# Leaving out ten matrix products on constants ahead of the first product on data

## The diff under test

The ten products on `ones`, the wait for the memset ahead of them on TensorE, and their count are left out. The memset stays. Later waits on the same semaphore (`consts_set` at 2, ahead of the second block) stay too.

```diff
 X_GROUPS = ((1, 2), (2, 4), (4, 8), (8, 12), (12, KT))
-WARM_UP = 10
...
-            pe.wait_ge(consts_set, 1)
-            for _ in range(WARM_UP):
-                pe.matmul(ps[:, 2 * NT - 1, 0:P], ones[:, :], ones[:, :], start=True, stop=True)
-
             for k in range(KT):
                 c = k // CK
                 pe.wait_ge(x_lo_ready, k + 1)
```

## What the kernel has to compute

```python
for l in range(DEPTH):                       # DEPTH = 1
    h = _rmsnorm(x, norm_mix[l])
    proj = jnp.einsum('bsd,de->bse', h, w_in[l])         # 2048 x 4096
    b, c, xt, v = ...                                     # four parts of 1024
    y_conv = _short_conv_mixer(b, c, xt, conv_w[l])
    y_pool = _pool_mixer(v, pool_w[l], pool_scale[l])
    y = jnp.concatenate([y_conv, y_pool], axis=-1)
    x = x + jnp.einsum('bse,ed->bsd', y, w_out[l])        # 2048 x 2048
    h = _rmsnorm(x, norm_mlp[l])
    u = jax.nn.relu(jnp.einsum('bsd,df->bsf', h, w_up[l]))   # 2048 x 8192
    x = x + jnp.einsum('bsf,fd->bsd', u * u, w_down[l])      # 8192 x 2048
return _rmsnorm(x, norm_final)
```

## Baseline

| what | value |
|---|---|
| median of 3 runs | 950.07 us (949.92 to 950.45) |
| the profiled execution's own time | 950.1 us |
| its span | 948.2 us |
| TensorE products (PE) busy | 938.6 us, 99% |
| VectorE (DVE) busy | 772.2 us, 81% |
| ScalarE (ACT) busy | 549.2 us, 58% |
| granted TensorE clock, 0 to 80 us | 1.00 in every stretch |
| TensorE idle until its first product | 1.0 us |
| first piece of `w_hi` by ScalarE | 4.52 to 5.13 us |
| first activation's low part by VectorE | 4.65 to 5.13 us |
| last product on TensorE | ends at 939.9 us |

### Its profile

One profiled execution on the slowest core, in us unless ns is written; L12 is line 12 of the kernel. 1 busy time (PEld: TensorE's weight loads), 2 busy tenths in 40 slices (PEclk: granted clock), 3 DMA queues, 4 the chain that ended last, 5 costly groups with the idle time before them and its releaser, 6 DMA issues.

```text
span 948.2 us, 11965 instructions
## 1 busy us (share of the span) xinstructions
PE 938.6 (99%) x4880; PEld 808.0 (85%) x4880; DVE 772.2 (81%) x647; ACT 549.2 (58%) x445; POOL 59.6 (6%) x76
## 2 busy tenths in 40 slices
PE   9999999999999999999999999999999999999996
PEld 8888888888888888888888888888888888888885
DVE  7697776988866798798788879878877987887897
ACT  7744335655644656575575557557565755746565
POOL 0000000100000101010000101000010100001000
PEclk9999999999999999999999999999999999999999
DMA  9966452899856999999999999999999999999972
GB/s 333 418 229 224 176 198 101 251 284 298 281 213 228 275 289 334 333 275 355 281 314 299 295 357 271 321 286 311 298 297 361 267 316 288 312 300 298 340 188 89
DMA packets 39653, 265.12 MB, mean 280 GB/s; under 512 B 4401, under 2 KB 4785, under 8 KB 8369
## 3 DMA queue, kind: packets, MB, share of 16 engines
q1 hardware_dynamic: 29376, 191.62, 50.5%
q0 software_dynamic: 9792, 71.31, 38.0%
q10 hardware_dynamic: 432, 1.46, 0.4%
HBM read 262.28 MB, written 2.10 MB: 279 GB/s over the span
## 4 chain that ended last, share of the span: by engine, by line
PE 98%; DMA 1%; DVE 0%; issue 0%; SPq 0%; ACT 0%; DVEq 0%
PE ps L512 37%; PE ps L515 19%; PE ps L765 10%; PE ps L763 10%; PE ps L769 10%; PE ps L675 3%; PE ps L681 2%; PE ps L654 1%; PE ps L656 1%; PE ps L806 1%; PE ps L660 1%; PE ps L812 1%; DMA w_raw<-w_stream 1%; PE ps L537 0%; PE ps L582 0%; DVE x L1775 0%
## 5 line engine op out<-in xcount | busy, mean ns | idle before, releaser
L512 PE MATMUL ps<-act_a,w_hi 128*128 128x512 f32 x1536 | 367.5, 390 | 0.3 <-ACT w_hi L897 0.3
L1446 DVE TENSOR_TENSOR w_lo<-w_raw,w_hi 128x2048 fp32r<-128x2048 f32 x144 | 328.7, 2286 | 10.5 <-ACT w_hi L961 9.2
L512 PEld LDWEIGHTS ps<-act_a,w_hi 128*128 128x128 f32 x1536 | 285.0, 188 | 57.4 <-issue 0.5
L961 ACT ACTIVATE w_hi<-w_raw 128x2048 fp32r<-128x2048 f32 x144 | 274.5, 1912 | 87.4 <-PE ps L769 39.0
L515 PEld LDWEIGHTS ps<-act_a,w_lo 128*128 128x128 f32 x1536 | 198.4, 191 | 8.4
L515 PE MATMUL ps<-act_a,w_lo 128*128 128x256 f32 x1536 | 201.3, 283 | 0.0
L765 PE MATMUL ps<-w_hi,act_b 128*128 128x512 f32 x420 | 164.2, 391 | 0.0
L763 PE MATMUL ps<-w_hi,act_b 128*128 128x512 f32 x420 | 164.0, 390 | 0.0
L961 ACT ACTIVATE w_hi<-mix_mem 128x2048 fp32r<-128x2048 f32 x51 | 97.6, 1913 | 110.4 <-PE ps L515 87.2
L1446 DVE TENSOR_TENSOR w_lo<-mix_mem,w_hi 128x2048 fp32r<-128x2048 f32 x51 | 116.8, 2290 | 51.9 <-ACT w_hi L961 51.5
L769 PE MATMUL ps<-w_lo,act_b 128*128 128x512 f32 x420 | 112.2, 389 | 0.0
(11 more groups left out here) (122 smaller groups left out, 546.6 us busy)
## 6 DMA issues: line engine op xcount, KB each, us to landing
w_raw<-w_stream SPq DMA_DIRECT2D x106, 1024.0 KB, 8.6
w_raw<-w_quads SPq DMA_DIRECT2D x49, 1024.0 KB, 9.8
mix_mem<-w_quads POOLq DMA_DIRECT2D x45, 1024.0 KB, 11.7
mix_mem<-w_quads SPq DMA_DIRECT2D x15, 1024.0 KB, 7.9
w_raw<-w_quads POOLq DMA_DIRECT2D x15, 1024.0 KB, 12.6
mix_mem<-w_stream POOLq DMA_DIRECT2D x6, 1024.0 KB, 9.3
w_raw<-w_stream SPq DMA_DIRECT2D x16, 256.0 KB, 7.3
x<-x_rows SPq DMA_DIRECT2D x2, 1024.0 KB, 16.4
```

The source lines that it names most:

```text
L512: return pe.matmul(ps[:, bank, :], weights_hi, act, start=first, stop=False)
L961: act.activation(w_hi[:, g % 4, :], raw, ACT.Copy).then_inc(hi_ready, inc)
L1446: dve.tensor_tensor(out=w_lo[:, g % 4, :], in0=raw, in1=w_hi[:, g % 4, :].bitcast(F32), op=ALU.subtract).then_inc(lo_ready, inc)
```

## Measured

The edit hardly moved the run time (+0.14%).

Over 22 runs of each kernel on the same chips, the changed kernel takes 951.78 us (950.66 to 952.31) and the one before 950.41 us (949.80 to 950.82). The difference of the medians is +1.37 us; the ratio is 1.0014, interval 1.0008 to 1.0020: slower by a seventh of a per cent. The profiled execution took 951.79 us, with a span of 950.0 us against 948.2 us. TensorE's products are busy for 935.2 us instead of 938.6 us. (The forecast of 951.5 us was +1.4 us on the 950.07 us of the three runs before.)

A forecast was written before the change was run, and what follows sets the result against it. TensorE was taken to bound the kernel almost throughout. Start at 5.15 us, two steps of 2.8 us and half of 4.3 us end at 10.1 us, against 8.68: 950.07+1.4 = 951.5 us, range 950.4 to 953.2 us.

The forecast's parts named there:

- the loss reaches the end whole: TensorE, from the first block to the end: everything behind the third step starts some 1.4 us later too.
- the ten products delayed nothing: Kernel start, 1.00 to 5.60 us: the constant products do not delay the first product on data; at most 0.15 us gained.
- the clock follows TensorE's own work: Kernel start: TensorE's clock stayed at 1.2 GHz until roughly 5.3 us, and only work brought it to 2.4 GHz.
- strongest counter-case: Kernel start: the clock rises at about 5.3 us in either case; 949.9 us, no change or a shade faster; no separate chance.
- The slow stretch: First steps on data: slow clock for 4.3 us, half of it added; loss 1.0 us if 3.4 us, 2.8 us if 7 us.
- The start of the data: First block: without the constant products, TensorE begins on the data at about 5.15 us, against 5.29 us before.
- The time that the kernel before loses anyway: First block, up to the third step at 8.68 us: an idle 0.30 us was named; two steps take 2.8 us.

## Looking back

### Why the prediction was right, and which terms were off

**The cause.** In this kernel TensorE works at 1.2 GHz when it begins and rises to 2.4 GHz only after 3.1 to 5.5 us of full products. Ahead of the data it has nothing to do, so the ten products on constants took that slow stretch at no cost; without them it falls on the first products on data, and TensorE, which bounds the kernel to the end, hands the delay on: +1.37 us. Three comparisons show it, counted in steps (the eight products on one of the 16 pieces of the first block). The first step takes 2.70 us without the constant products and 1.54 us with them. With ten products of one column in their place, ending at 5.43 us as the old ones did at 5.60 us, the step again takes 2.70 us and the kernel 951.76 us, against 951.78 us with the products gone and 950.38 us with the ten full ones. With fifteen full ones the data starts later than in either trace of the changed kernel, at 6.98 us, but at the full clock, and the kernel takes 950.95 us.

In the Trainium skill, "TensorE: Matmul & The Clock Gate", section "Part 1: The HAM clock gate", the rule reads: "the default state is throttled, and activity releases the throttle". The traces agree: after the very first load (285 to 288 ns) weight loads take 327 to 338 ns at first and 187 to 192 ns once the clock is up, in all six.

The six traces, by the timeline of TensorE (us; "landing" is the start of the first reader of the transfer `first`, which carries the first activations):

| kernel | landing | data starts | slow stretch on data | first five steps | sixth step |
|---|---|---|---|---|---|
| before | 4.11 | 5.29 | 0.1 | 7.85 | 13.14 |
| changed | 5.22 | 6.39 | 3.1 | 8.52 | 14.91 |
| changed, second trace | 4.93 | 6.11 | 5.5 | 9.61 | 15.72 |
| ten products of one column | 4.29 | 5.46 | 3.3 | 8.62 | 14.08 |
| five products | 4.96 | 6.13 | 5.3 | 9.51 | 15.64 |
| fifteen products | 4.84 | 6.98 | 0 | 7.08 | 14.06 |

**That the loss reaches the end whole: right.** The prediction read this from TensorE's 938.6 busy microseconds of 948.2. In all six traces the span ends 934.9 to 935.0 us after the sixth step (as the chain of work places it).

**That the ten products delayed nothing (at most 0.15 us to be gained): right.** The data waits for its transfer. It starts 1.17 to 1.18 us after the landing in the kernel before, in both traces of the changed one, and with the one-column and the five products; only fifteen products push it further, to 2.14 us.

**That the clock follows TensorE's own work, not the time or the other engines: right.** The strongest counter-case was that the clock rises at about 5.3 us in any case. It rose at about 9.5 and 11.6 us in the two traces of the changed kernel, though ScalarE and VectorE had begun on the data by 5.8 us in both. But not any work of TensorE will do: the one-column products did not bring it up.

**The slow stretch, taken as 4.3 us of work, with 3.4 and 7 us as its bounds: near the mean of four traces, too sure as a number.** On data it lasted 3.1, 5.5, 3.3 and 5.3 us. Two of these four lie below the lower bound, and none is near 7 us. Half of the 4.3 us, 2.15 us, was entered as its cost. Measured against the 7.08 us that five steps take at full clock, it cost 8.52-7.08 = 1.44, 9.61-7.08 = 2.53, 8.62-7.08 = 1.54 and 9.51-7.08 = 2.43 us, a little less than half of the stretch each time; the mean is 1.99 us. The two long stretches come from executions that were the slowest of their 11, so this mean is probably too high for a typical run.

**The start of the data, taken as 5.15 us: off.** The landing lies between 4.1 and 5.2 us in the six traces, with and without constant products. That is a scatter of the executions and no effect of the change. In the first pair of traces the data started 1.10 us later, where 0.14 us earlier was forecast.

**The time that the kernel before loses anyway: counted as 0.59 us, measured as 0.77 us.** A later end of the first steps is partly absorbed by waits that were there before. The prediction counted this up to the third step (8.68-5.29-2.8 = 0.59 us, of which it named only the recorded wait of 0.30 us) and took it that nothing holds TensorE up behind it. This step was wrong. These are rows of the kernel before, at its fifth step:

```profile
10.89 0.63 ACT L897 ACTIVATE w_hi<-w_raw 128x512 fp32r<-128x512 f32 x1 [0.16 <-DMA w_raw<-w_stream]
...
11.63 0.76 PEld L512 LDWEIGHTS ps<-act_a,w_hi 128*128 128x128 f32 x4
...
11.66 1.16 PE L512 MATMUL ps<-act_a,w_hi 128*128 128x512 f32 x4
```

The first weight load of the step comes 0.11 us after ScalarE has finished the high part (11.52 us), as it did 0.12 us after it at the third step (8.53 and 8.65 us), while the last weight load of the fourth step had started at 11.32 us. TensorE waited for the fifth piece, and the modelled length of the products ahead hides it. In all, the first five steps took 13.14-5.29 = 7.85 us, 0.77 us over 7.08 us. ScalarE finishes that high part between 11.38 and 11.66 us in all six traces, so in the kernel before a start of the data as late as 13.14-7.08 = 6.06 us would by this estimate have cost nothing.

For the first pair of traces the account is: with the later landing but a full clock the sixth step would have started at 6.39+7.08 = 13.47 us instead of 13.14, and it started at 14.91 us. So of the 1.77 us, 0.33 us is the landing and 1.44 us is the clock. In the other traces with a slow stretch the landing accounts for at most 0.07 us of a sixth step that comes 0.94 to 2.58 us later.

**How good the hit is.** Over 22 runs it is +1.37 us, where +1.4 was forecast. The mechanism was right; that the number is so close is partly luck. The forecast was -0.14 (start) +2.15 (clock) -0.59 (absorbed); the first pair of traces gave +1.10, +1.44 and -0.77 us, so the start was 1.24 us and the clock 0.71 us off, in opposite directions.

**What stays open.** What decides between 3 and 5.5 us of slow work in one execution or the next was not tried. How long the slow stretch is in a typical run is not known either, as only one execution of each set of runs was traced.

### What to carry to other kernels

If TensorE bounds a kernel and idles at its start, work on constants in that idle time can be free and take the slow clock off the data; here it is worth 1.4 us. In this kernel ten full products that ran right up to the data did it. Five of them followed by 2.6 us of idle time, or ten with a single column, were worth nothing, and fifteen held the data up, to 6.98 us, and gave 950.95 us against 950.38 us with ten, a difference within the interval. Read the clock from the lengths of weight loads and the spacing of equal products, not from the clock record alone. And look for waits behind the last one that is recorded: a weight load that starts just after its input is ready shows one.

### What the runs showed that was not expected

- TensorE's queue and weight loads can be occupied without bringing the clock up. Twenty passes with a full weight load and one column each took 4.43 us without idle time, as the twenty with 128 columns had taken 4.60 us; after them the data still ran at 1.2 GHz for 3.3 us.
- The same program meets the rise at quite different moments: 3.1 and 5.5 us after the first product on data in two traces of the changed kernel. This fits the wider spread of its times, 950.60 to 952.65 us in 11 runs, where fifteen products ahead of the data gave 950.47 to 951.24 us.
- The granted clock reads 1.00 in every trace over the stretches in which TensorE works at half pace. The Trainium skill warns that recorded clock-gate events were seen to be unreliable, in "TensorE: Matmul & The Clock Gate", section "Seeing it yourself". The traces here fit that, and the measured pace (products 0.46 us apart where later ones are 0.23 us apart) decides.
